# Whole turns of x and plain turns of the conditioning rows in a one-core hybrid decoder step

### What is the reference?

```python
def rmsnorm(x, g):
    xf = x.astype(jnp.float32)
    y = xf * lax.rsqrt(jnp.mean(xf * xf, axis=-1, keepdims=True) + RMS_EPS)
    return (y * g.astype(jnp.float32)).astype(x.dtype)

def layer_forward(x, c, lw, cw, nsa_fn, conv_prev):
    ada = jax.nn.silu(c) @ lw['w_ada'] + lw['b_ada']          # (rows, 6 * 2048)
    sh1, sc1, g1, sh2, sc2, g2 = jnp.split(ada[:, None, :], 6, axis=-1)
    h = rmsnorm(x, lw['norm1_g']) * (1 + sc1) + sh1
    parts = jnp.split(h @ lw['w_in'], list(np.cumsum(W_IN_SPLITS)[:-1]), axis=-1)
    ...                                                       # compressed, selected and window attention; short conv
    x = x + g1 * (mixed @ lw['w_out'])
    h2 = rmsnorm(x, lw['norm2_g']) * (1 + sc2) + sh2
    x = x + g2 * (jnp.square(jax.nn.relu(h2 @ lw['w_mlp1'])) @ lw['w_mlp2'])
```

### Which lines change?

There are two parts. The 64 sample rows of x are loaded as two halves of their features, stacked on 128 partitions, so that one 128x128 turn gives the sample columns of two feature tiles (i and i + 8); tiles 8 to 15 need no turn of samples. ScalarE takes the sample columns of both tiles to `mx` in a copy of their own, the squares of the first eight tiles are 384 wide, and VectorE adds the two sample halves of the sum at the end. In the conditioning panels the two products with `sel9` become two plain transposes by the identity; the four groups are then summed by a reduction on VectorE, and the bias is added in a second instruction, which waits for the first.

```diff
--- before.py
+++ after.py
@@ -201,7 +201,7 @@
 
         x_rows = at("x_rows", [P, 3, D], A_RING + 32768)
         rows = at("rows", [P, 8, P], A_HI + 98304 + 6272 + 2048)
-        sq_start = at("sq_start", [P, 4, NT], A_HI + 98304 + 128)
+        sq_start = at("sq_start", [P, 4, NT + NSM], A_HI + 98304 + 128)
         pe_rows = at("pe_rows", [P, 256], A_HI + 98304 + 128 + 5120)
 
         w1_hi = [at(f"w1_hi{k}", [P, CLEN, P], A_HI + 32768 * k, F32R) for k in range(2)]
@@ -210,7 +210,7 @@
         KEYS = KVW + 2
         w1 = [at("w1_k", [P, CLEN, P], A_KT + 4 * 8 * KEYS), at("w1_v", [P, CLEN, P], A_HI + 49152)]
         h_tmp = [at("h_tmp0", [P, 4, NT], A_KT + 4 * 8 * KEYS), at("h_tmp1", [P, 4, NT], A_HI + 98304 + 128)]
-        sqa0 = at("sqa0", [P, NT], A_KT + 4 * 8 * KEYS + 5120)
+        sqa0 = at("sqa0", [P, NT + NSM], A_KT + 4 * 8 * KEYS + 5120)
         keyT_hi = at("keyT_hi", [P, 4, KEYS], A_KT, F32R)
         keyT_lo = at("keyT_lo", [P, 4, KEYS], A_KT + 4 * 4 * KEYS, F32R)
         chunks = at("chunks", [P, CSTR, KVW], A_RING)
@@ -349,6 +349,7 @@
         s_ada_pe = sem("ada_panel_multiplied")
         s_ada_row = sem("ada_rows_copied")
         s_ada_t = sem("ada_rows_turned")
+        s_ada_sum = sem("ada_groups_summed")
         s_ada_ev = sem("ada_panel_copied")
         s_silu = sem("silu_of_c_done")
         s_sq = sem("squares_done")
@@ -497,7 +498,9 @@
             sp.dma_start(w2[:, 0, :], A["w_cmp_k2"][0]).then_inc(s_w2, 16)
             sp.dma_start(w2[:, 1, :], A["w_cmp_v2"][0]).then_inc(s_w2, 16)
             sp.dma_start(x_rows[:, 0:2, :], A["x_prompt"][0].rearrange("(t p) n -> p t n", p=P)).then_inc(s_xrows, 16)
-            sp.dma_start(x_rows[0:NSM, 2, :], A["x_sample"].rearrange("b s n -> (b s) n")).then_inc(s_xrows, 16)
+            for half in range(2):
+                sp.dma_start(x_rows[NSM * half:NSM * half + NSM, 2, 0:D // 2],
+                             A["x_sample"].rearrange("b s n -> (b s) n")[:, D // 2 * half:D // 2 * half + D // 2]).then_inc(s_xrows, 16)
             def ada_panel(n, slot):
 
                 sp.dma_start(ada_raw[:, slot, :, :], w_ada[:, :, ds(n * 256, 256)]).then_inc(s_ada[slot], 16)
@@ -858,10 +861,14 @@
                 if 8 <= k < 16:
                     for i in (2 * k - 16, 2 * k - 15):
                         act.wait_ge(s_tr, 3 + i)
-                        act.activation(mx[:, i, :], bank[6 + i % 2][:, 0:NT], ACT.Copy).then_inc(s_x0, 1)
+                        n = NPR + 2 * NSM if i < CH else NPR
+                        turned = bank[6 + i % 2]
+                        if i < CH:
+                            act.activation(mx[:, i:KT:CH, NPR:NT], turned[:, NPR:n].rearrange("p (k t) -> p k t", k=2), ACT.Copy)
+                        act.activation(mx[:, i, 0:NPR], turned[:, 0:NPR], ACT.Copy).then_inc(s_x0, 1)
                         if i >= 4:
                             act.wait_ge(s_sqp0, i - 3)
-                        act.activation(sq_start[:, i % 4, :], bank[6 + i % 2][:, 0:NT], ACT.Square).then_inc(s_sq, 1)
+                        act.activation(sq_start[:, i % 4, 0:n], turned[:, 0:n], ACT.Square).then_inc(s_sq, 1)
                 if k == 16:
                     act.wait_ge(s_pe_b, 5)
                 if k == 18:
@@ -1299,18 +1306,17 @@
                     last.then_inc(s_pe_b, 1)
                 if 8 <= k < 16:
                     if k == 8:
-                        pe.wait_ge(s_xrows, 32)
+                        pe.wait_ge(s_xrows, 48)
                         pe.wait_ge(s_prm, 10)
                     for i in (2 * k - 16, 2 * k - 15):
                         if i >= 2:
                             pe.wait_ge(s_sq, i - 1)
-                        for tt in range(3):
-                            n = P if tt < 2 else NSM
-                            last = tr(bank[6 + i % 2][:, P * tt:P * tt + n], x_rows[0:n, tt, P * i:P * i + P], ident[0:n, 0:n])
+                        for tt in range(3 if i < CH else 2):
+                            last = tr(bank[6 + i % 2][:, P * tt:P * tt + P], x_rows[:, tt, P * i:P * i + P], ident[:, :])
                         last.then_inc(s_tr, 1)
                 if k == 17:
-                    pe.wait_ge(s_sqp0, KT)
-                    mm(bank[7][:, 0:NT], ones[:, :], sqa0[:, :], start=True, stop=True).then_inc(s_nsum, 1)
+                    pe.wait_ge(s_sqp0, KT + 1)
+                    mm(bank[7][:, 0:NT], ones[:, :], sqa0[:, 0:NT], start=True, stop=True).then_inc(s_nsum, 1)
                 if k == 18:
                     pe.wait_ge(s_w2, 32)
                     pe.wait_ge(s_nsum, 2)
@@ -1353,7 +1359,7 @@
 
                 pe.wait_ge(s_ada_row, n + 1)
                 for half in range(2):
-                    last = mm(bank[5][:, 16 * half:16 * half + NSEQ], ada_row[:, P * half:P * half + P], sel9[:, :], start=True, stop=True)
+                    last = tr(bank[5][:, P * half:P * half + P], ada_row[:, P * half:P * half + P], ident[:, :])
                 last.then_inc(s_ada_t, 1)
 
             def ada_slots(b, kind, first, last):
@@ -1874,7 +1880,11 @@
                         dve.wait_ge(s_sq, i + 1)
                         if i:
                             dve.wait_ge(s_sqp0, i)
-                        V.tensor_tensor(sqa0[:, :], sqa0[:, :], sq_start[:, i % 4, :], ALU.add).then_inc(s_sqp0, 1)
+                        n = NPR + 2 * NSM if i < CH else NPR
+                        V.tensor_tensor(sqa0[:, 0:n], sqa0[:, 0:n], sq_start[:, i % 4, 0:n], ALU.add).then_inc(s_sqp0, 1)
+                    if k == 15:
+                        dve.wait_ge(s_sqp0, KT)
+                        V.tensor_tensor(sqa0[:, NPR:NT], sqa0[:, NPR:NT], sqa0[:, NT:NT + NSM], ALU.add).then_inc(s_sqp0, 1)
                 if k == 17:
                     dve.wait_ge(s_nsum, 1)
                     V.tensor_scalar(rbc[:, :], bank[7][:, 0:NT], 1.0 / D, EPS, ALU.mult, ALU.add).then_inc(s_nsum, 1)
@@ -1946,7 +1956,10 @@
             def ada_out(n, col):
 
                 dve.wait_ge(s_ada_t, n + 1)
-                V.tensor_tensor(ada[:, ds(col, 2), :], bank[5][:, 0:32].rearrange("p (a c) -> p a c", a=2)[:, :, 0:NSEQ],
+                V.tensor_reduce(ada[:, ds(col, 2), :], bank[5][:, 0:256].rearrange("p (a g s) -> p a s g", a=2, g=4)[:, :, 0:NSEQ, :],
+                                AX.X, ALU.add).then_inc(s_ada_sum, 1)
+                dve.wait_ge(s_ada_sum, n + 1)
+                V.tensor_tensor(ada[:, ds(col, 2), :], ada[:, ds(col, 2), :],
                                 b_ada[:, ds(col, 2)].unsqueeze(2).to_broadcast([P, 2, NSEQ]), ALU.add).then_inc(s_ada_ev, 1)
 
             def ada_slots(b, kind, first, last):
```

### What does the profiler show before the change?

The page is one execution under the profiler, slowest core; times in us unless marked ns, Lnnn a source line. Parts: engine busy times, 40 slices in busy tenths (PEclk is TensorE's granted clock), DMA queues, the critical chain, the costliest instruction groups (busy, mean ns, idle before and its releaser), DMA issues.

```text
span 3160.6 us, 59223 instructions
## 1 busy us (share of the span) xinstructions
PE 3076.3 (97%) x22558; PEld 2820.6 (89%) x22558; DVE 1520.8 (48%) x2611; ACT 1191.4 (38%) x1816; POOL 438.4 (14%) x584
## 2 busy tenths in 40 slices
PE   8999999999999999999999899999799999999998
PEld 6888878899999999999998555899799999999998
DVE  5333335454553433333575666555544444444454
ACT  5333334232232333333675343333433332432433
POOL 5444442000100010000101333000000000000000
PEclk9999999999999999999999999999899999999999
DMA  8766665677887876655432999655345444454443
GB/s 257 265 193 196 207 194 170 224 230 243 274 278 251 275 257 214 221 164 163 136 109 81 370 367 327 223 170 159 94 149 159 139 154 153 139 159 144 149 149 98
DMA packets 430191, 624.26 MB, mean 198 GB/s; under 512 B 14775, under 2 KB 358776, under 8 KB 428816
## 3 DMA queue, kind: packets, MB, share of 16 engines
q1 hardware_dynamic: 372978, 411.16, 40.8%
q0 software_dynamic: 56208, 210.81, 20.0%
q10 hardware_dynamic: 864, 0.34, 0.0%
HBM read 603.52 MB, written 35.25 MB: 202 GB/s over the span
## 4 chain that ended last, share of the span: by engine, by line
PE 94%; DMA 2%; DVE 2%; issue 1%; ACT 1%; SPq 0%; ACTq 0%; POOL 0%; POOLq 0%; DVEq 0%
PE bank L1459 22%; PE bank L1460 22%; PE bank L1461 22%; PE bank L1384 4%; PE bank L1386 4%; PE bank L1385 4%; PE bank L1327 4%; PE bank L1644 3%; PE bank L1415 2%; PE bank L1670 2%; PE bank L1348 1%; PE bank L1604 1%; DMA sb_raw<-in_w_in 1%; PE bank L1576 1%; PE bank L1652 1%
## 5 line engine op out<-in xcount | busy, mean ns | idle before, releaser
L1988 DVE TENSOR_TENSOR sb_w_lo<-sb_raw,sb_w_hi 128x1024 fp32r<-128x1024 f32 x592 | 724.3, 1225 | 688.5 <-ACT sb_w_hi L979 660.0
L1459 PE MATMUL bank<-sb_act_hi,sb_w_hi 128*128 128x320 f32 x3200 | 1001.6, 313 | 22.8 <-DVE sb_act_lo L2015 14.5
L1461 PE MATMUL bank<-sb_act_lo,sb_w_hi 128*128 128x320 f32 x3200 | 991.7, 310 | 0.0
L1460 PE MATMUL bank<-sb_act_hi,sb_w_lo 128*128 128x320 f32 x3200 | 991.5, 310 | 0.0
L979 ACT ACTIVATE sb_w_hi<-sb_raw 128x1024 fp32r<-128x1024 f32 x592 | 624.0, 1055 | 858.3 <-PE bank L1461 828.7
L1459 PEld LDWEIGHTS bank<-sb_act_hi,sb_w_hi 128*128 128x128 f32 x3200 | 603.7, 189 | 35.5 <-issue 26.0
L1460 PEld LDWEIGHTS bank<-sb_act_hi,sb_w_lo 128*128 128x128 f32 x3200 | 603.8, 189 | 0.0
L1461 PEld LDWEIGHTS bank<-sb_act_lo,sb_w_hi 128*128 128x128 f32 x3200 | 603.2, 188 | 0.0
L1935 DVE TENSOR_TENSOR sb_keyT_lo<-bank,sb_keyT_hi 128x512 fp32r<-128x512 f32 x256 | 176.7, 692 | 306.4 <-ACT sb_keyT_hi L916 306.2
L1459 PE MATMUL bank<-sb_hid_hi,sb_w_hi 128*128 128x320 f32 x1024 | 317.5, 310 | 0.0
L1461 PE MATMUL bank<-sb_hid_lo,sb_w_hi 128*128 128x320 f32 x1024 | 316.4, 309 | 0.0
(11 more groups left out here) (382 smaller groups left out, 3348.5 us busy)
## 6 DMA issues: line engine op xcount, KB each, us to landing
sb_raw<-in_w_mlp SPq DMA_DIRECT2D x64, 2048.0 KB, 9.0
sb_raw<-in_w_in SPq DMA_DIRECT2D x60, 2048.0 KB, 8.3
sb_ada_half<-in_w_ada POOLq DMA_DIRECT2D x64, 1024.0 KB, 7.9
sb_ada_raw<-in_w_ada SPq DMA_DIRECT2D x16, 2048.0 KB, 16.9
sb_krow<-in_cache_nsa_kv SPq DMA_DIRECT2D x128, 256.0 KB, 6.8
sb_vrow<-in_cache_nsa_kv POOLq DMA_DIRECT2D x128, 256.0 KB, 5.9
sb_raw<-in_w_conv_proj SPq DMA_DIRECT2D x8, 2048.0 KB, 8.3
sb_raw<-in_w_attn_proj SPq DMA_DIRECT2D x8, 2048.0 KB, 8.4
```

What stands on the lines that cost most here:

```text
L1459: mm(out, w_hi[:, buf, k, :], x_hi[:, kk, :], start=(kk == 0), stop=False)
L1460: mm(out, w_lo[:, buf, k, :], x_hi[:, kk, :], start=False, stop=False)
L1461: last = mm(out, w_hi[:, buf, k, :], x_lo[:, kk, :], start=False, stop=(kk == KT - 1))
L1988: V.tensor_tensor(w_lo[:, buf], raw[:, (t // 2) % 2, CH * ch:CH * ch + CH, P * (t % 2):P * (t % 2) + P], w_hi[:, buf].bitcast(F32), ALU.su ...
```

### How long did it take before?

| | before |
|---|---|
| time, median of 3 runs | 3167.21 us (3167.11 to 3170.36) |
| profiled execution, span | 3160.6 us |
| TensorE busy | 3076.3 us (97%) |
| VectorE busy | 1520.8 us (48%) |
| ScalarE busy | 1191.4 us (38%) |
| chain that ended last | TensorE 94%, DMA 2%, VectorE 2%, ScalarE 1% |
| granted TensorE clock, 0 to 1320 us | 1.00 |

### What happened to the run time?

The edit saved 0.51% of the run time.

The kernel with the change took 3148.23 us, the median of 4 runs (3146.12 to 3154.32), beside 3167.16 us for the kernel before (4 runs, 3165.51 to 3170.36): the ratio is 0.9949, interval 0.9937 to 0.9961. Run again beside 21 runs of the kernel before (median 3163.21 us, 3158.28 to 3170.87), the same kernel took 3148.01 us, ratio 0.9956, interval 0.9940 to 0.9973. So the gain is 15 to 19 us, and the kernel before scatters by more than the difference of these two numbers.

A forecast was written before the change was run, and what follows sets the result against it. The prediction took TensorE to bound the kernel (busy 97% of the span). Its terms, 8.2 us from the conditioning rows and 2.7 us from the turns of x, summed to 10.9 us saved, giving 3156.3 us, range 3151 to 3163.

The forecast's parts named there:

- TensorE's time from one instruction to the next is what counts, and VectorE has room: Whole kernel: TensorE is busy 97% of the span, VectorE 48%, so VectorE's added reduction and wait per panel should not show.
- The four instructions of the two products with the selection matrix become two: Conditioning panels: TensorE is held 0.20 us instead of 0.37, saving 0.17 us in each of 48 panels, 8.2 us.
- ScalarE leaves nothing to gain: Turns of x with samples: TensorE could save 0.45 us each, but two more copies bring ScalarE to 3.0 us; nothing counted.
- In the four steps without samples: Turns of x without samples aboard: six turns become four, saving 0.68 us each, 2.7 us.
- Turns of 64 rows cost more than whole ones: Turns of x: six, two of them with 64 rows, take 1.09 us, 0.18 each, where whole ones take 0.10.
- ScalarE or the row gathers may pace the start: Start of the kernel: a smaller doubt that ScalarE or the row gathers set the pace there; no size given.
- Turns between other products may cost more than in a run of four: Turns standing between other products: a smaller doubt that each costs more than in a run of four; no size given.

### Why was the prediction right in direction and too small?

The forecast was 3156.3 us with a range of 3151 to 3163 us: 8.2 us from the conditioning panels and 2.7 us from the turns of x. The measured 3148.2 us is faster, as forecast, and 3 us below the range. Forecast was a gain of 10.9 us; measured were 18.9 us beside the first runs of the kernel before, and 15.2 us beside 21 others.

**The cause.** TensorE runs without a gap through most of the kernel, and the change takes time from its path in two places. With the conditioning part alone the kernel took 3151.8 us and with the x part alone 3158.0 us, beside 3163.2 before: 11.4 and 5.3 us, and both together 15.2 us. The trace accounts for the second measurement's profile (span 3144.7) against the profile of before (3160.6). The points are the starts of the first turn of x, of the first, 16th, 17th and 18th panel turns, of the last one, and of the scaling of the second norm:

| stretch | before, us | change, us | gain |
|---|---|---|---|
| start to first turn of x | 42.2 | 41.6 | 0.6 |
| to first panel turn | 49.9 | 45.6 | 4.4 |
| to last panel turn in the compression (15 panels) | 431.1 | 427.6 | 3.5 |
| to first dense panel turn | 64.9 | 64.5 | 0.4 |
| to second dense panel turn | 23.7 | 25.8 | -2.1 |
| to last panel turn (30 panels) | 701.8 | 695.2 | 6.6 |
| to the scaling of the second norm | 903.8 | 901.7 | 2.1 |
| to the end | 943.1 | 942.7 | 0.4 |

The main cause is that a conditioning panel's turn is two instructions in place of four; the second is that turns of x which are all 128 rows high, and fewer of them, hold TensorE for less. The conditioning panels between dense products are the cleanest: 6.6 us over 30 intervals is 0.22 us each. The same stretch took 695.2 us with the conditioning part alone and 701.8 us with the x part alone.

**Step by step.**

- *TensorE's time from one instruction to the next is what counts, and VectorE has room.* Right. With four more dependent additions per panel on VectorE, 0.85 us each time (1.22 us from the reduction to the last addition, where the change has 0.37), the ratio to the kernel before stayed at 0.9955.
- *The four instructions of the two products with the selection matrix become two, and save 0.17 us a panel, 8.2 us in all.* The mechanism was right, the size too small. The term was 0.37 less 0.20, the 0.20 being half of a run of four key turns that takes 0.41 us. But that run stood behind the turns of 64 rows, and elsewhere four key turns take 0.35 us; and half of a run does not cost half. Between turns the starts are 0.11 us apart, and the last turn holds TensorE for only 0.03 us when a float32r product follows. So two turns between dense products take 0.11 + 0.03 = 0.14 us and four instructions 3 x 0.11 + 0.03 = 0.36, and the change saves 0.22. In the compression other turns follow, and two take 0.22 in place of 0.36, with 0.36 in place of 0.39 for the key turns behind them, which makes 0.18; the pace of the full panels there fell by 0.245 us each (65.30 to 64.81 us for two). The other 0.07 is spread over the 32 us to the next panel, some 0.01 us at a time. It is there too (0.06 and 0.08 us) when the turn is four instructions of 128 columns again, so it doesn't come from their number; its cause is open. Together 3.5 us over 15 panels, that is 0.23 each, and 0.22 between dense products make 16 x 0.23 + 32 x 0.22 = 10.7 us, in place of 8.2. That the number of instructions is the main cause is shown from two sides: as float32 products with the identity, 128 columns wide and two instructions each, the turn takes 0.36 us again between dense products and the kernel 10 to 11 us more than with the change; and with every plain turn made twice it takes 0.35 us and 9.0 us more.
- *In the four steps with samples (those of the compression in which the sample rows of x are turned too) ScalarE leaves nothing to gain.* Wrong, and this is the step that failed in kind. The estimate was 3.0 us of ScalarE per step against 2.96 us for the step. Measured, each step took 2.50 us. The price of an added copy was right (0.28 to 0.30 us long), but lengths of activations don't add up: the next one starts before the last has ended. The rows of before showed it already: from the first eviction to the key copy, 54.75 to 56.04, the four evictions of 0.44 us hold ScalarE for 0.32 us each, and so 1.3 us and not 1.8, and the first of them finds ScalarE idle for 1.07 us. The ScalarE lines of that step, in the timeline of all engines:

```profile
54.75 0.44 ACT L861 ACTIVATE sb_mx<-bank 128x320 f32<-128x320 f32 x1 [1.07 <-PE bank L1309]
...
55.09 0.43 ACT L864 ACTIVATE sb_sq_start<-bank 128x320 f32<-128x320 f32 x1
...
55.40 0.44 ACT L861 ACTIVATE sb_mx<-bank 128x320 f32<-128x320 f32 x1
...
55.72 0.46 ACT L864 ACTIVATE sb_sq_start<-bank 128x320 f32<-128x320 f32 x1
...
56.04 0.63 ACT L916 ACTIVATE sb_keyT_hi<-bank 128x512 fp32r<-128x512 f32 x1
```

  After the change the sample copy starts at 44.68, the other copy at 44.85, the square at 45.12 and the next tile's sample copy at 45.49, so a tile holds ScalarE for 0.81 us and not for the 1.16 that its three lengths add up to. Two tiles and the key copy make 1.6 and 0.7, some 2.3 us, below TensorE's 2.5. So the part that was set to nothing gave 4 x 0.46 = 1.8 us. (The forecast put what TensorE could save there at 0.45 us a step; its own figures, six turns at 0.10 in place of 1.09, make it 0.48.) The Trainium skill, page "ScalarE: Activation LUTs", section What ACT_TABLE_LOAD costs, says that back-to-back ACTIVATEs overlap by about 93 ns; here the overlap is 0.12 us an instruction, and either figure, taken off seven activations, would have put ScalarE below the step of 2.96 us.
- *In the four steps without samples 0.68 us each, 2.7 us.* Right: 2.96 to 2.28 us.
- *Turns of 64 rows cost more than whole ones.* Right. Six turns took 1.09 us with two of them at 64 rows and 0.66 us with all whole. The kernel before shows a gap of 0.17 us in the weight loads ahead of each switch to a 64-row load (the first at 54.44 us, the second at 55.01), and its four key turns behind took 0.41 us in place of 0.35. The Trainium skill, page "TensorEngine Tiling (Array Packing)", section Key Properties, says that changing the tiling mode drains TensorE; these gaps fit that, and the run with whole turns has none of them.
- *ScalarE or the row gathers may pace the start.* Something paced it, but neither of these: TensorE waited for the sample rows of x at their first turn, 1.1 us in one profile of the change and 3.5 us in the other. With the conditioning part alone, where x is loaded as before, it waited 1.4 us, so the wait doesn't need the split load; the rows landed at 41.6 and 43.4 us in the two profiles of the change, 41.8 with the conditioning part alone and 41.9 before. Nor is it a gain that brought TensorE there early: in all seven profiles with an edit TensorE began the last cache turns ahead of x at 38.0 to 38.5 us, before at 40.4, and the conditioning part alone changes nothing that runs so early.
- *Turns between other products may cost more than in a run of four.* It came out the other way: 0.07 us each between dense products, 0.11 each in front of key turns, and 0.10 in the run.

The first measurement's 18.9 us is more than the traces explain. The kernel before is the scattering side: its median was 3167.2, 3163.2 and 3164.6 us in three sets, while the change gave 3148.2 and 3148.0. What moved the kernel before between the sets was not settled. The 2.1 us given back between the first two dense panel turns are time at the lower clock, and not at the turns. No wait lies in that stretch in either kernel; with the change the dense products in its first 5.4 us start 0.27 us apart, before 0.15. Busy time and granted clock there (the columns are explained at the end of this document), before and then the change:

```profile
588.13:593.53 5.40, 5.40 (x38) 5.40 (x39) 3.36 (x9) 1.96 (x2) 0.00 (x0) 1.00 0.09 30
```

```profile
579.28:584.68 5.40, 5.40 (x21) 5.40 (x22) 3.56 (x9) 0.89 (x1) 0.00 (x0) 0.51 0.07 24
```

Just ahead TensorE had stood idle for 2.6 us before and for 4.1 us with the change, both behind a load of weights for which ScalarE waited; and before, a spell of 0.27 us starts lay ahead of that (576.7 to 580.2 us), in the stretch above, where the change has none. With the x part alone, where the panels are turned as before, it was idle for 4.0 us, the clock was 0.56 and the stretch took 25.9 us; with the longer chain on VectorE 2.6 us, 1.00 and 23.5 us. So it goes with the clock and not with the kind of turn; what moves the idle time was not tested. The 2.5 us won after the last panel turn, where the code is the same, are scatter: the eight profiles took 1844.4 to 1849.9 us there, two of them of the same kernel 1844.4 and 1847.8.

### What carries over to other kernels?

Price a short TensorE instruction from its start to the start of the next, in the very neighbourhood in which it will stand, and don't halve the price of a run: the last of it may cost a quarter of the others. A short float32 product with few columns is two instructions, each about as dear as a whole 128-column turn (0.11 us), so trading it for a plain turn pays even when the new one is wider, as long as the engine that has to finish the work has room. Keep a run of turns to whole 128-row tiles: the two switches to 64 rows and back cost 0.43 us in six turns. And for an engine that you suspect of being full, take the starts of its instructions and not the sum of their lengths.

### What did the runs show of the hardware?

- Four short instructions held TensorE for 0.35 to 0.37 us between dense products whether they were products of 9 columns, products of 128 columns or plain turns of 128; two plain turns held it for 0.13 to 0.14 us. The starts of the single instructions in the trace tell why a second pair costs more (0.22 us) than the first: they are 0.11 us apart, and the product starts 0.03 us behind the last turn (with 9 columns the 0.03 us lie behind the first instruction, and the product starts 0.11 us behind the last). In front of other turns there is no such short step: two took 0.22 us and four 0.44.
- Activations that follow each other on ScalarE start before the last one has ended: four of 0.44 us in 1.29 us.
- A plain float32 turn lasts 0.27 us in the trace, but the next instruction starts 0.11 us after it when it is a turn and 0.03 us after it when it is a float32r product. The Trainium skill, page "TensorE: Matmul & The Clock Gate", section PE-mode transpose, gives about 275 ns for a 128x128 bf16 transpose in a kernel and says that access latency makes up most of it. The length here is the same, for float32, and the spacing shows how little of it holds the engine.
- A wait at the start can cost more than its length. Busy time and granted clock of the stretch 40 to 60 us; the columns are the stretch, its length, busy us of TensorE, of its weight loads, of VectorE, ScalarE and GpSimd (instructions in brackets), the granted clock as a share of 2.4 GHz, DMA share and GB/s. First the profile with the wait of 3.5 us, then that with 1.1 us:

```profile
40.00:60.00 20.00, 16.51 (x89) 14.50 (x90) 10.95 (x19) 11.71 (x37) 7.00 (x8) 0.83 0.42 139
```

```profile
40.00:60.00 20.00, 18.38 (x117) 15.51 (x115) 14.64 (x26) 15.26 (x48) 7.57 (x8) 1.00 0.49 165
```

  In the first the products behind the wait start 0.43 us apart in place of 0.23, from 45.5 to 48.2 us, where the granted clock is 0.50, the 1.2 GHz level. It wasn't the length of the wait alone that decided: over the same stretch the clock was 1.00 with waits of 1.1 and 1.3 us, 0.91 with 1.4, 1.8, 2.0 and 4.1 us, and 0.83 with 3.5 us. From the first turn of x to the first panel turn, behind the wait, kernels with both parts or the x part took 45.5 to 45.6 us at 1.00, 46.8 to 47.2 us at 0.91 and 48.4 us at 0.83.
